# The second matrices of a mixture-of-experts layer issued from ScalarE's DMA queue instead of SyncE's

### Which function is being tuned?

```python
def hierarchical_moe(h, w_grp, b_grp, w_exp, b_exp, w1, w3, w2):
    ...                                    # gate: (tokens, 16), two entries per token are not zero
    out = jnp.zeros_like(t)
    for e in range(N_EXPERTS):             # 16
        hid = jax.nn.silu(t @ w1[e]) * (t @ w3[e])      # w1, w3: 1024 x 512
        out = out + gate[:, e:e + 1] * (hid @ w2[e])    # w2: 512 x 1024
    return out.reshape(B, S, D)
```

### What was edited?

The loads of w2 for the experts from the fourth on (e + 2 for e of 1 and above) leave SyncE's program, with the wait that stood ahead of them. ScalarE's program issues them on its own hardware queue, right behind its reading of the y of expert e - 1. The destinations, the sizes and the semaphores that count the arrivals are the same. The first three w2 of each layer are still issued by SyncE.

```diff
@@ block.sync
                     elif L + 1 < DEPTH and e == NE - 1:
                         load_unit(L + 1, 2)
                         load_unit(L + 1, 3)
-                    if e >= 1 and e + 2 < NE:
-                        sp.wait_ge(y_done, L * NE + e)
-                        load_w2(L, e + 2)
                     if L + 1 < DEPTH and e == NE - 3:
                         load_unit(L + 1, 0)
                         load_unit(L + 1, 1)
@@ block.scalar, moe(L)
                 act.wait_ge(table_ready, L + 1)
 
+                def load_w2(L, e):
+
+                    dst, done = (extra[:, :], extra_in) if e % 3 == 2 else (ring[:, w2_slot(L, e), :],
+                                                                            landed[w2_slot(L, e)])
+                    act.dma_start(dst.rearrange("p (c n) -> p c n", c=2),
+                                  a["moe_w2"][L][e].rearrange("(c r m) d -> r c (m d)", c=2, m=2)).then_inc(done, 16)
+
                 def take_y(e):
 
                     j = e % 2
@@
                     if e >= 1:
                         take_y(e - 1)
+                        if e + 2 < NE:
+                            load_w2(L, e + 2)
                 take_y(NE - 1)
```

### Where does the old version spend its time?

The page is one execution under the profiler, slowest core; times in us unless marked ns, Lnnn a source line. Parts: engine busy times, 40 slices in busy tenths (PEclk is TensorE's granted clock), DMA queues, the critical chain, the costliest instruction groups (busy, mean ns, idle before and its releaser), DMA issues.

```text
span 1060.8 us, 15995 instructions
## 1 busy us (share of the span) xinstructions
PE 981.5 (93%) x6360; PEld 700.8 (66%) x6360; DVE 350.7 (33%) x723; ACT 343.8 (32%) x598; POOL 307.3 (29%) x293
## 2 busy tenths in 40 slices
PE   5999998999889999978799999899898999999994
PEld 4987987798655555544399786479775555455451
DVE  3251464213453333322310043421336333233234
ACT  5655313545511111111355533444551111111012
POOL 3875642754310000000168500175340000001000
PEclk9999999999989999999899999999998999999997
DMA  9994532421739999999985532332264999999941
GB/s 347 394 274 159 190 128 79 159 107 54 281 154 425 424 422 428 423 427 422 394 292 167 179 132 91 147 133 107 79 235 182 399 424 428 426 422 425 417 159 40
DMA packets 54678, 280.47 MB, mean 264 GB/s; under 512 B 2472, under 2 KB 3504, under 8 KB 38064
## 3 DMA queue, kind: packets, MB, share of 16 engines
q1 hardware_dynamic: 53088, 276.55, 66.2%
q10 hardware_dynamic: 1488, 2.48, 0.7%
HBM read 275.62 MB, written 1.06 MB: 261 GB/s over the span
## 4 chain that ended last, share of the span: by engine, by line
PE 79%; DMA 8%; DVE 6%; ACT 4%; issue 1%; POOL 1%; DVEq 0%; ACTq 0%; SPq 0%; POOLq 0%
PE ps L1470 24%; PE ps L1770 20%; PE ps L1799 10%; DMA ring<-in_moe_w 7%; PE ps L1808 3%; PE ps L1486 3%; PE ps L1504 3%; PE ps L1491 3%; PE ps L1715 1%; PE ps L1442 1%; PE ps L1560 1%; PE ps L1699 1%; PE ps L1754 1%; PE ps L1542 1%; PE ps L1508 1%
## 5 line engine op out<-in xcount | busy, mean ns | idle before, releaser
L654 POOL TENSOR_TENSOR arena_r<-ring,arena_r 128x512 fp32r<-128x512 f32 x112 | 145.5, 1310 | 192.5 <-ACT arena_r L704 186.3
L1770 PE MATMUL ps<-ring,arena 128*64 128x256 f32 x1536 | 175.2, 381 | 5.4 <-DMA ring<-in_moe_w 5.4
L1770 PEld LDWEIGHTS ps<-ring,arena 128*64 128x64 f32 x1536 | 111.0, 137 | 69.4 <-issue 21.7
L617 POOL COPY arena<-arena 128x256 f32 x64 | 24.0, 403 | 404.8 <-PE ps L1770 327.6
L654 POOL TENSOR_TENSOR vmem_r<-ring,kmem_r 128x512 fp32r<-128x512 f32 x80 | 106.5, 1347 | 81.8 <-ACT kmem_r L704 77.5
L1799 PE MATMUL ps<-ring,xs 128*64 128x512 f32 x384 | 91.1, 617 | 7.9 <-DVE xs L1328 4.5
L1342 DVE SCALAR_TENSOR_TENSOR hT_r<-ps,st,hT_r 64x512 fp32r<-64x512 f32 x64 | 48.0, 750 | 138.3 <-ACT hT_r L919 137.3
L704 ACT ACTIVATE arena_r<-ring 128x512 fp32r<-128x512 f32 x112 | 68.8, 631 | 65.5 <-PE ps L1470 65.5
L926 ACT ACTIVATE xs<-ps 128x256 f32<-128x256 f32 x32 | 12.3, 384 | 222.4 <-PE ps L1770 222.4
L1470 PE MATMUL ps<-arena_r,hT_r 128*128 128x512 f32 x256 | 70.7, 396 | 1.8 <-issue 1.8
L704 ACT ACTIVATE kmem_r<-ring 128x512 fp32r<-128x512 f32 x80 | 49.4, 630 | 56.2 <-PE ps L1470 56.0
(11 more groups left out here) (307 smaller groups left out, 1560.5 us busy)
## 6 DMA issues: line engine op xcount, KB each, us to landing
ring<-in_moe_w SPq DMA_DIRECT2D x66, 2048.0 KB, 19.6
spare<-in_moe_w SPq DMA_DIRECT2D x10, 2048.0 KB, 17.7
arena<-in_moe_w SPq DMA_DIRECT2D x10, 2048.0 KB, 22.7
extra<-in_moe_w SPq DMA_DIRECT2D x10, 2048.0 KB, 22.5
ring<-in_xa_wkv SPq DMA_DIRECT2D x7, 2048.0 KB, 11.0
ring<-in_even_w_in SPq DMA_DIRECT2D x6, 2048.0 KB, 20.8
ring<-in_odd_w_qkv SPq DMA_DIRECT2D x6, 2048.0 KB, 22.5
ring<-in_xa_wq SPq DMA_DIRECT2D x4, 2048.0 KB, 8.9
```

The costliest lines, as they stand in the source:

```text
L617: g_.tensor_copy(hsel[:, k, (e % 2) * CAP:(e % 2 + 1) * CAP], hd[:, k, bass.ds(at, CAP)]).then_inc(hsel_ready, 1)
L654: g_.tensor_tensor(lo, ring[:, slot(L, u), k * 512:(k + 1) * 512], hi.bitcast(F32), ALU.subtract).then_inc(piece_lo, 1)
L1770: ins = t.matmul(bank(to)[64 * c:64 * c + 64, r * S:(r + 1) * S], tokens[:, k, :], w[:, k, c, :], start=(k == 0), stop=(k == KD - 1))
```

### How fast was the old version?

| | us |
|---|---|
| median of 3 executions | 1065.52 (1061.62 to 1066.34) |
| the profiled execution, its own time | 1062.6 |
| its span in the trace | 1060.8 |
| TensorE matmul busy | 981.5 (93%) |
| ScalarE busy | 343.8 (32%) |
| bytes read from HBM | 275.62 MB, 261 GB/s over the span |
| SyncE's queue (q1) | 276.55 MB, 66.2% of the 16 DMA engines' span |
| ScalarE's queue (q10) | 2.48 MB, 0.7% |

### What was expected?

The prediction took the DMA engines to bound the second half of the first layer's experts. Two w2 loads of 4.92 us ahead of the last w1 gave +9.8 us on about 1064 us: 1074 us, range 1064 to 1080 us.

### What happened to the run time?

Run time went up by 0.62%.

| | kernel before | changed kernel |
|---|---|---|
| median of 16 executions | 1061.43 us (1055.83 to 1066.34) | 1067.96 us (1063.36 to 1071.71) |
| the profiled execution, its own time | 1062.6 us | 1063.36 us |
| its span in the trace | 1060.8 us | 1061.1 us |
| SyncE's queue (q1) | 276.55 MB | 222.02 MB |
| ScalarE's queue (q10) | 2.48 MB | 57.00 MB |

The ratio is 1.0062, with a 95% interval of 1.0044 to 1.0080: the changed kernel is slower by about 6.5 us. The profiled execution of the changed kernel happens to be the fastest of its sixteen, so the two spans must not be set against each other. Stages and distances within them can be.

The account below looks back on a forecast made before the run.

Parts of the forecast that it names:

- What bounds the stage: Second half of first layer's experts: DMA engines full at 426 and 423 GB/s, TensorE busy 17.20 of 21 us.
- The main cause: First layer's experts: queue order decides who waits; w2 on a second queue lands earlier, w1 and w3 later.
- The size, 9.8 us predicted: End of first layer's experts: both last w2 go ahead of the last expert's w1, 2 x 4.92 = 9.8 us later.
- about two experts: Moved w2 loads: on the second queue each lands about two experts before it is used.
- The base: Whole kernel: time with no loss about 1064 us, on a base that scatters by 4 us.
- Nothing given back afterwards: After the first layer's experts: engines 0.55 busy from 545 us, TensorE not waiting for them, so no delay is recovered.
- The second layer, 0 to 2 us predicted: Second layer: TensorE loses time to extra rounds and never waits for a load; 0 to 2 us counted.
- The way to no loss: First layer's end: second queue served sparingly, w2 still behind last w1 and w3; about 1064 us (within 0.5%: 0.22).

### Why was the prediction right in its direction and too high in its size?

**What bounds the stage.** The prediction said that the DMA engines, not TensorE, bound the second half of the first layer's experts. This held: they ran at 423 to 427 GB/s in both kernels, while TensorE was busy 16.8 to 17.2 us of 21 and 17.7 to 18.6 us of 22.

**The main cause.** The prediction said that the order of the bytes decides: on a queue of its own w2 lands earlier than it is used, and w1 and w3 of earlier experts land later for it. This is the cause. With all the w2 loads moved, TensorE begins on the last w3 of the first layer (the second matrix of the last expert) 5.7 us later, counted from SyncE's first issue in the layer's expert loop, just as that matrix lands, and the kernel takes 6.5 us more (ratio 1.0062, 1.0044 to 1.0080). With everything on one queue, and only w2 issued ahead of w1 and w3 instead of behind them, the kernel was slower by a factor of 1.0096: w1 of the last expert landed 6.8 us late, 4.9 us of it for the load that now stood ahead of it. With the second layer's w2 alone on ScalarE's queue the ratio was 1.0006 (0.9985 to 1.0028). So neither the second queue nor ScalarE's issue, 0.38 us each, makes the loss.

**The size, 9.8 us predicted.** This step was mis-sized. The prediction let both of the last w2 pass w1 of the last expert completely, so that w1 came two loads, 9.8 us, late. In the changed kernel w1 landed only 4.4 us late (187.9 us after the first issue of the loop instead of 183.5 us) and w3 6.9 us late (195.3 instead of 188.3 us). Neither w2 passed w1 completely: the last but one landed 2.3 us after w1 and ahead of w3 (505.4 against 503.1 and 510.5 us), and the last one 4.0 us after w3, at 514.5 us. Of the 6.9 us one whole load makes 4.9 us, and the part of the last w2 that had gone ahead of w3 fits the rest. And 1.3 us were covered, as TensorE in the kernel before did not reach w3 until 1.3 us after its landing (504.04 against 502.7 us).

Both w2 pass completely when the second queue is empty otherwise: with the last two w2 alone moved, w1 of the last expert landed 9.8 us late, w3 began 9.9 us late, and the ratio was 1.0097. With all w2 moved, the second queue is backlogged: a w2 took 31.4 us from issue to landing (median of the first layer), where the two that were moved alone took 16.3 and 18.6 us. So w2 did not land "about two experts" before its use either, as the prediction had it: the last three landed 9.8, 8.9 and 6.3 us before TensorE used them, at some 15 us for an expert.

**How the two queues share the engines.** From 440 to 480 us they moved 761 and 757 packets, 11.08 MB and 5.81 MB, packets of 14.6 KB and 7.7 KB. Equal numbers alone would not show that the queues take turns, because w2 is a third of the bytes that are asked for. The runs with other loads show it. With w1 and w3 cut into pieces of 8 KB, and w2 as before, the queues moved 222 and 218 packets from 484 to 492 us while a w2 moved, and w2 had 53% of the bytes. A w2 then landed in 15.1 us (median) and the ratio rose to 1.0156, while the same pieces on one queue gave 1.0032.

The Trainium skill's page "DMA: Bandwidth & Descriptors", section "Queues, rings and completion order", states that each DMA engine goes round robin between the queues that it has work for, a packet at a time. The trace agrees with it, with the counts above (761 and 757, 222 and 218).

**The base.** The prediction's 1074 us is its 9.8 us on a base of about 1064 us, its time for no loss. The median of sixteen executions of the kernel before is 1061.4 us. So of the 6 us between 1074 and 1068.0 us some 3 us are the base and some 3 us the overtaking, 9.8 us against 6.5 us. The trace shows 5.7 of these 6.5 us.

**Nothing given back afterwards.** After the first layer's experts TensorE waits for no load in either kernel, as predicted, so the later start is not caught up by the loads. The profiled pair nevertheless reaches the second layer's expert loop after the same time, 507.6 us from the common start in both (822.00 less 314.40 and 822.84 less 315.22): TensorE's clock differs. The kernel before has a slow stretch from 514 to 520 us and one from 684 to 690 us, with a mean granted clock of 0.72, where the changed kernel has 1.00:

```profile
514.00:520.00 6.00, 5.35 (x16) 1.46 (x16) 1.30 (x4) 0.27 (x1) 0.00 (x0) 0.72 1.05 388
...
684.00:690.00 6.00, 4.17 (x20) 4.08 (x21) 4.02 (x8) 2.60 (x4) 0.00 (x0) 0.72 0.60 226
```

```profile
520.00:525.00 5.00, 3.65 (x16) 1.06 (x16) 1.76 (x5) 0.47 (x1) 0.00 (x0) 1.00 1.05 386
...
685.00:692.00 7.00, 4.18 (x26) 3.05 (x25) 4.82 (x9) 2.99 (x6) 0.00 (x0) 1.00 0.75 284
```

No gain of the change is shown by this. The mean granted clock of the changed kernel's other fifteen executions was 0.971 to 0.979, that of the profiled one 0.981, and it was the fastest.

**The second layer, 0 to 2 us predicted.** It is nearer to 0: no wait for a load, and a ratio of 1.0006 when it was changed alone.

**The way to no loss.** The prediction named a second queue served so sparingly that w2 still lands behind w1 and w3 of the last expert. This is what happened to the last w2, whose landing came 4.0 us after that of the last w3; the w2 before it landed at 505.4 us, ahead of w3, and that alone is a delay of 4.9 us.

**What stays open.** Putting the last two w2 of the first layer back left a ratio of 1.0042 (1.0019 to 1.0065). The trace explains 2.5 us of it, by w3 of the last expert but one, 5.3 us late. The measured 3.9 us between the medians is compatible with that within the interval, but the remainder was not traced. The same is true of the 8 KB pieces on two queues: 12.9 us late at the last w3, some 17 us in all.

Nor is it shown how much of the loss comes by way of TensorE's clock outside that stretch. The mean granted clock was 0.974 over the 16 executions of the changed kernel and 0.978 over the 40 of the kernel before that were taken beside the experiments. Among those 40, an execution with a clock lower by 0.001 took about 0.7 us longer. So an estimate from these numbers is that 2 to 3 us of the loss go with the lower clock. Whether the longer waits cause it, the runs do not show.

### What carries over to other kernels?

In this kernel the DMA engines were full, and moving a load to another queue added no bandwidth (423 to 427 GB/s before and after); it only changed which bytes came first. Before such a move, write down the order in which the consumer needs the bytes, and ask for each matrix what will stand ahead of it then. A load that is issued early and needed late, as w2 here, belongs behind the more urgent ones in the same queue. The queue with the smaller packets got the smaller part (34% of the bytes at 7.7 KB beside 14.6 KB, 53% at 8 KB beside 8 KB). And the short queue was served faster than the backlogged one, so a move of two loads (+9.9 us) cost more than a move of all of them (+5.7 us).

### What did the runs show of the hardware?

- Two hardware queues with work moved equal numbers of packets: 384 and 377 from 330 to 350 us and 761 and 757 from 440 to 480 us in the changed kernel, at 34 to 35% of the bytes for the queue with packets of 7.7 KB beside 14.6 KB. With 8 KB pieces on both it was 222 and 218 from 484 to 492 us, and 53% of the bytes.
- The behaviour of TensorE's clock behind waits: in the changed kernel three `first` groups came behind waits of 3.0 us for a load and took 5.34 to 5.36 us instead of 3.67 us. From 434 to 439 us the granted clock was 0.66, a mix of the levels of 1.2 and 2.4 GHz, and from 443 to 446 us 1.00. The run with the last two w2 put back had two waits of 3.0 and 3.1 us with no slow group behind them, 3.67 us each. Behind a wait of 2.3 us for VectorE, the last `second` of the layer took 5.35 us in the kernel before and 3.65 us in the changed one. So waits of these lengths brought the slow level in some cases and not in others. In the changed kernel the three slow groups did not delay the last w3, since it began just as it landed. In the run on one queue with w2 issued first, one slow group did cost 1.7 us.
- The rate of HBM loads fell from 423 to 426 GB/s to 420 to 421 GB/s when each w1 and w3 of the first layer was cut into pieces of 8 KB per partition, on one queue.
